# Turning blocks on TensorE in the one-pass 4-byte type

## The diff under test

The stationary operand, the identity and the PSUM output of every turn in the table are read and written as F32R instead of float32. New names are given to the same memory in that type. Three turns stay in float32: the conv vectors, `spread`, and the statistics of the convolution's norm. The identity is built in float32 and copied into an F32R tile by GpSimd. The first tile, the 16 meta rows, is turned in both types; a million times the difference is added to the low part of that tile (the factor is 1048576). This adds eight float32 turns, three small VectorE operations and one GpSimd copy at the start.

```diff
--- before.py
+++ after.py
@@ -90,7 +90,9 @@
         O0 = W0 + 16384
         Z0 = O0 + KT * T * 4
 
-        ident = at("ident", [P, P], C0)
+        ident_r = at("ident", [P, P], C0, F32R)
+        ident = ident_r[:].bitcast(F32)
+        ident_f = at("ident_f", [P, P], S0 + 2 * SLOT)
         ones_mean = at("ones_mean", [P, P], C0 + 512)
         NV = TAPS + 6
         conv_vec = at("conv_vec", [P, KT, NV], C0 + 1024)
@@ -225,6 +227,18 @@
         sq9e = at("sq9e", [P, D], O0 + 16384)
 
         PS = ctx.enter_context(nc.psum_tensor("PS", [P, 8, 512], F32))
+
+        exact = at("exact", [P, KT, META], S0 + 2 * SLOT + 1024)
+        x_stage_t = at("x_stage_t", [P, 4, D], O0, F32R)
+        silu_z_t = at("silu_z_t", [P, KT, T], O0, F32R)
+        rows3_t = [silu_z_t[:, :, c:c + P] for c in (400, 528, 656)]
+        k_decayed_t = at("k_decayed_t", [P, GH, P], S0 + 2 * SLOT, F32R)
+        v_rows_t = at("v_rows_t", [P, NX, D], O0, F32R)
+        score_t = [at(f"score_t{s}", [P, SEQ], A0 + 32768 + s * 4096, F32R) for s in range(4)]
+        first_score_t = [at(f"first_score_t{s}", [P, SEQ], S0 + SLOT + s * 4096, F32R) for s in range(2)]
+        normed7_t = [at(f"normed7_t{s}", [P, D], B0 + 8192 + s * 4096, F32R) for s in range(2)]
+        ff_acc_t = at("ff_acc_t", [P, NX, D], Z0, F32R)
+        p_stage_t = at("p_stage_t", [P, KT, D], O0, F32R)
 
         def banks(b, n, cols=None):
 
@@ -424,14 +438,14 @@
         def turn_row(src, rows, bank):
 
             for k in range(KT):
-                last = nc.tensor.transpose(blocks(bank)[:, k, 0:rows], src[0:rows, k * P:(k + 1) * P], ident[0:rows, 0:rows])
+                last = nc.tensor.transpose(blocks(bank)[:, k, 0:rows].bitcast(F32R), src[0:rows, k * P:(k + 1) * P], ident_r[0:rows, 0:rows])
             return last
 
 
         def turn_blocks(src, rows, bank):
 
             for k in range(KT):
-                last = nc.tensor.transpose(blocks(bank)[:, k, 0:rows], src[0:rows, k, :], ident[0:rows, 0:rows])
+                last = nc.tensor.transpose(blocks(bank)[:, k, 0:rows].bitcast(F32R), src[0:rows, k, :], ident_r[0:rows, 0:rows])
             return last
 
 
@@ -441,9 +455,10 @@
 
         def consts_pool(pool):
             own = Chain(pool_start)
-            own.step(pool, nc.gpsimd.memset(ident[:], 0.0))
-            own.step(pool, nc.gpsimd.affine_select(out=ident[:], in_=ident[:], compare_op=ALU.not_equal, fill=1.0, base=0,
+            own.step(pool, nc.gpsimd.memset(ident_f[:], 0.0))
+            own.step(pool, nc.gpsimd.affine_select(out=ident_f[:], in_=ident_f[:], compare_op=ALU.not_equal, fill=1.0, base=0,
                                              pattern=[[-1, P]], channel_multiplier=1))
+            own.step(pool, nc.gpsimd.tensor_copy(ident_r[:], ident_f[:]))
             own.step(pool, nc.gpsimd.memset(ones_mean[:], 1.0 / D))
 
         def inputs_sync(sp):
@@ -462,16 +477,20 @@
                 sp.dma_start(vec_rows[r0:r0 + m, :], src).then_inc(vec_in, 16)
 
         def inputs_tensor(pe):
-            pe.wait_ge(pool_start, 3)
+            pe.wait_ge(pool_start, 4)
 
             def turn(t):
                 pe.wait_ge(x_in[t % 4], 16 * (t // 4 + 1))
                 after(pe, part_lo, t - 1)
-                turn_row(x_stage[:, t % 4, :], TILES[t][1], 4 + 2 * (t % 2)).then_inc(turned, 1)
-
+                turn_row(x_stage_t[:, t % 4, :], TILES[t][1], 4 + 2 * (t % 2)).then_inc(turned, 1)
+
+            pe.wait_ge(x_in[0], 16)
+            for k in range(KT):
+                last = nc.tensor.transpose(blocks(0)[:, k, 0:META], x_stage[0:META, 0, k * P:(k + 1) * P], ident[0:META, 0:META])
+            last.then_inc(vec_turned, 1)
             for t in range(5):
                 turn(t)
-            pe.wait_ge(pool_start, 5)
+            pe.wait_ge(pool_start, 6)
             conv_chunk_products(pe, 0)
             turn(5)
             turn(6)
@@ -495,16 +514,28 @@
             unit_high(act, 1, 1)
             high(7)
             high(8)
-            act.wait_ge(vec_ready, 1)
+            act.wait_ge(vec_ready, 4)
             conv_chunk_left(act, 0)
             conv_chunk_left(act, 1)
 
         def inputs_vector(dve):
+            dve.wait_ge(part_hi, 1)
+            meta = slice(0, META)
+            nc.vector.tensor_tensor(xl[:, :, meta], blocks(4)[:, :, meta], xh[:, :, meta].bitcast(F32), ALU.subtract).then_inc(vec_ready, 1)
+            dve.wait_ge(vec_turned, 1)
+            nc.vector.tensor_copy(exact[:], blocks(0)[:, :, meta]).then_inc(vec_ready, 1)
+            dve.wait_ge(vec_ready, 2)
+            nc.vector.tensor_tensor(exact[:], blocks(4)[:, :, meta], exact[:], ALU.subtract).then_inc(vec_ready, 1)
+            dve.wait_ge(vec_ready, 3)
+            nc.vector.scalar_tensor_tensor(out=xl[:, :, meta], in0=exact[:], scalar=1048576.0, in1=xl[:, :, meta].bitcast(F32),
+                                           op0=ALU.mult, op1=ALU.add).then_inc(part_lo, 1)
             for t, (c0, n) in enumerate(TILES):
+                if t == 0:
+                    continue
                 dve.wait_ge(part_hi, t + 1)
                 nc.vector.tensor_tensor(xl[:, :, c0:c0 + n], blocks(4 + 2 * (t % 2))[:, :, 0:n],
                                         xh[:, :, c0:c0 + n].bitcast(F32), ALU.subtract).then_inc(part_lo, 1)
-            dve.wait_ge(vec_turned, 1)
+            dve.wait_ge(vec_turned, 2)
             nc.vector.tensor_copy(conv_vec[:].rearrange("p k r -> p (k r)"), PS[:, 3, 0:KT * NV]).then_inc(vec_ready, 1)
 
 
@@ -619,7 +650,7 @@
             for half in range(2):
                 cols = slice(half * P, (half + 1) * P)
                 pool.wait_ge((raw_ready, p_in)[half], 16)
-                high, done, low = ((pool_start, 4, pool_start), (unit_hi, 1, unit_ready))[half]
+                high, done, low = ((pool_start, 5, pool_start), (unit_hi, 1, unit_ready))[half]
                 nc.gpsimd.tensor_copy(wh[0][:, :, cols], raw[:, :, cols]).then_inc(high, 1)
                 pool.wait_ge(high, done)
                 nc.gpsimd.tensor_tensor(wl[0][:, :, cols], raw[:, :, cols], wh[0][:, :, cols].bitcast(F32), ALU.subtract).then_inc(low, 1)
@@ -920,7 +951,7 @@
             def turn(t):
                 pe.wait_ge(h1_done, t + 1)
                 after(pe, part_lo, t, H1)
-                turn_blocks(rows3[t % 3], TILES[t][1], turn_bank3(t)).then_inc(turned, 1)
+                turn_blocks(rows3_t[t % 3], TILES[t][1], turn_bank3(t)).then_inc(turned, 1)
 
 
             def bank_of(t):
@@ -1287,7 +1318,7 @@
             pe.wait_ge(kdec_ready, c + 1)
             pe.wait_ge(z_min, c + 1)
             for h in range(GH):
-                last = nc.tensor.transpose(PS[0:n, 0, h * P:(h + 1) * P], k_decayed[:, h, 0:n], ident[:])
+                last = nc.tensor.transpose(PS[0:n, 0, h * P:(h + 1) * P].bitcast(F32R), k_decayed_t[:, h, 0:n], ident_r[:])
             last.then_inc(kt_done, 1)
 
         R_STEPS = 3 * KT
@@ -1654,6 +1685,10 @@
 
             return v_rows[:, 1 + j % 2, :]
 
+        def normed5_t(j):
+
+            return v_rows_t[:, 1 + j % 2, :]
+
         def gla_out_sync(sp):
             sp.wait_ge(pair_done, 2 * NX)
             load_unit(sp, U_GR + 2)
@@ -1687,12 +1722,12 @@
             def turn_gla(j):
                 pe.wait_ge(gla_ready, NX + j + 1)
                 after(pe, gla_lo, j)
-                turn_row(v_rows[:, j, :], P, 4).then_inc(gla_turned, 1)
+                turn_row(v_rows_t[:, j, :], P, 4).then_inc(gla_turned, 1)
 
             def turn(j):
                 pe.wait_ge(n5_done, j + 1)
                 after(pe, part_lo, j, N5)
-                turn_row(normed5(j), P, 6).then_inc(turned, 1)
+                turn_row(normed5_t(j), P, 6).then_inc(turned, 1)
 
             pe.wait_ge(early_ready, EARLY)
             pe.wait_ge(r_left, 2 * EARLY)
@@ -1962,6 +1997,10 @@
 
             return (i + 2) // 2
 
+        def score_t_of(s):
+
+            return first_score_t[s] if s < 2 else score_t[s % 4]
+
         def score_of(s):
 
             return first_score[s] if s < 2 else score[s % 4]
@@ -2047,7 +2086,7 @@
                 after(pe, prob_kept, min(s, SPLIT))
                 for kb in range(i + 1):
                     b = kb if kb < a else 4 + kb - a
-                    last = nc.tensor.transpose(blocks(4)[:, b, :], score_of(s)[:, block_cols(kb)], ident[:])
+                    last = nc.tensor.transpose(blocks(4)[:, b, :].bitcast(F32R), score_t_of(s)[:, block_cols(kb)], ident_r[:])
                 last.then_inc(prob_turned, 1)
 
             def values(p):
@@ -2348,7 +2387,7 @@
             def turn(j):
                 pe.wait_ge(n7_done, j + 1)
                 after(pe, part_lo, j, N7)
-                turn_row(normed7[j % 2], P, 6).then_inc(turned, 1)
+                turn_row(normed7_t[j % 2], P, 6).then_inc(turned, 1)
 
             def mix_products(q, e, halves=(0, 1)):
 
@@ -2998,8 +3037,8 @@
             pe.wait_ge(combined, comb_at(FPAIRS - 3, 5))
             for k in range(2):
```

(6 more changed lines are left out.)

## The computation

```python
h = concat(meta, x)                                   # 16 + 1024 rows of 1024
u = h @ conv_w_in + conv_b_in;  a, ga, z = split(u, 3)
c = depthwise_conv(a * sigmoid(ga), w_dw, 31 taps)
h = layer_norm(alpha * h + (silu(layer_norm(c)) * silu(z)) @ conv_w_out)
q, k, v, r, a1 = split(h @ gla_w_in)                  # then the scan over chunks of S and o
S = exp(b_last) * S + (k * exp(b_last - bc)).T @ v
h = layer_norm(alpha * h + (rms(o) * silu(r)) @ gla_w_out)
x = rms(h) @ w_in_2                                   # attention with forget gates, and pooling
p = softmax(q @ k.T + cumulated forget, causal);  mix = p @ v
h = h + rms(mix_normed @ w_out_2)
h = h + rms((silu(rms(h) @ w_gate) * (rms(h) @ w_up)) @ w_down)
out = h + sigmoid(h @ w_ple_gate) * rms(p_2 @ w_ple_proj)
```

## Baseline

| | before |
|---|---|
| median of three executions | 2149.73 us |
| the profiled execution | 2150.18 us, its span 2148.4 us |
| TensorE matmul busy | 2121.4 us (99%) |
| VectorE, ScalarE, GpSimd busy | 1266.9, 810.8, 1035.1 us |
| chain that ended last, TensorE's share | 88% |
| mean granted TensorE clock | 1.00 |

### One profiled run, no edit

One profiled execution on the slowest core, in us unless ns is written; L12 is line 12 of the kernel. 1 busy time (PEld: TensorE's weight loads), 2 busy tenths in 40 slices (PEclk: granted clock), 3 DMA queues, 4 the chain that ended last, 5 costly groups with the idle time before them and its releaser, 6 DMA issues.

```text
span 2148.4 us, 31642 instructions
## 1 busy us (share of the span) xinstructions
PE 2121.4 (99%) x12176; PEld 1832.5 (85%) x12176; DVE 1266.9 (59%) x1674; ACT 810.8 (38%) x1324; POOL 1035.1 (48%) x722
## 2 busy tenths in 40 slices
PE   8999999999999999999999999999999999999999
PEld 8999978899999998888787778878888888888787
DVE  3899988900059976630016545866666666666854
ACT  3454554112158742210226754342222222222453
POOL 3789941132257755022295631165556555555700
PEclk9999999999999999999999999999999999999999
DMA  4111123411100023221302022111111111111421
GB/s 159 42 40 40 61 79 89 135 47 40 40 21 1 2 99 131 85 70 40 118 1 85 2 99 108 49 40 54 53 59 42 55 49 59 58 39 49 177 73 55
DMA packets 128729, 136.65 MB, mean 64 GB/s; under 512 B 7054, under 2 KB 113294, under 8 KB 128492
## 3 DMA queue, kind: packets, MB, share of 16 engines
q1 hardware_dynamic: 128620, 135.11, 19.1%
HBM read 118.29 MB, written 16.81 MB: 63 GB/s over the span
## 4 chain that ended last, share of the span: by engine, by line
PE 88%; DVE 4%; POOL 3%; issue 3%; ACT 2%; DMA 1%; POOLq 0%; ACTq 0%; DVEq 0%
PE PS L377 47%; PE PS L2678 18%; PE PS L2010 3%; POOL side_sum L608 2%; PE PS L2050 2%; PE PS L2021 2%; PE PS L2063 2%; PE PS L427 2%; PE PS L416 2%; PE PS L2391 2%; PE PS L1309 1%; PE PS L1342 1%; PE PS L1723 1%; POOL wl L353 1%; PE PS L399 1%
## 5 line engine op out<-in xcount | busy, mean ns | idle before, releaser
L2877 DVE TENSOR_TENSOR ff_acc<-ff_acc,PS 128x512 f32<-128x512 f32 x320 | 216.2, 685 | 185.6 <-PE PS L377 185.0
L377 PE MATMUL PS<-xh,wh 128*128 128x352 f32 (+2 forms) x944 | 288.3, 337 | 1.1 <-ACT silu_z L563 1.1
L377 PE MATMUL PS<-xl,wh 128*128 128x352 f32 (+2 forms) x944 | 286.4, 335 | 0.0
L377 PE MATMUL PS<-xh,wl 128*128 128x352 f32 (+2 forms) x944 | 285.9, 334 | 0.0
L2593 POOL TENSOR_TENSOR xl<-raw,xh 128x512 fp32r<-128x512 f32 x120 | 164.4, 1378 | 136.6 <-ACT xh L2730 136.6
L660 DVE SCALAR_TENSOR_TENSOR PS<-glu,conv_vec,PS 128x1040 f32<-128x1040 f32 (+2 forms) x196 | 228.4, 1231 | 1.1
L377 PE MATMUL PS<-wh,xh 128*128 128x256 f32 (+1 forms) x712 | 208.1, 316 | 1.8 <-ACT r_silu L1615 0.9
L377 PE MATMUL PS<-wl,xh 128*128 128x256 f32 (+1 forms) x712 | 206.8, 314 | 0.0
L377 PE MATMUL PS<-wh,xl 128*128 128x256 f32 (+1 forms) x712 | 206.3, 313 | 0.0
L377 PEld LDWEIGHTS PS<-xh,wh 128*128 128x128 f32 x944 | 175.3, 189 | 9.1 <-issue 1.3
L377 PEld LDWEIGHTS PS<-xl,wh 128*128 128x128 f32 x944 | 174.9, 188 | 8.0
(11 more groups left out here) (455 smaller groups left out, 4972.9 us busy)
## 6 DMA issues: line engine op xcount, KB each, us to landing
rows<-h_rows SPq DMA_DIRECT2D x24, 512.0 KB, 3.3
dn_raw<-in_w_ffn_down_dram SPq DMA_DIRECT2D x22, 512.0 KB, 3.5
raw<-in_gla_w_in_dram SPq DMA_DIRECT2D x10, 1024.0 KB
raw<-in_w_ffn_gate_dram SPq DMA_DIRECT2D x20, 512.0 KB
raw<-in_w_ffn_up_dram SPq DMA_DIRECT2D x20, 512.0 KB
raw<-in_conv_w_in_dram SPq DMA_DIRECT2D x16, 512.0 KB, 7.4
raw<-in_w_in_dram SPq DMA_DIRECT2D x8, 1024.0 KB
h_rows<-rows SPq DMA_DIRECT2D x16, 512.0 KB, 2.6
```

The source lines that it names most:

```text
L377: last = nc.tensor.matmul(out_of(c, cn), s, x[:, c0:c0 + cn], start=n == 0 and m == 0, stop=n == len(terms) - 1 and m == 2)
L2877: nc.vector.tensor_tensor(x, x, PS[:, dn_bank(p, n), :], ALU.add).then_inc(dn_left, 1)
```

## A guess before measuring

TensorE was taken to bound the kernel where the change acts; 14 us in the dense stages, 9 in the attention, 1 in the scan and 0 at the start gave 24 us, so 2126 us, 2114 to 2150 in 8 of 10 cases.

## Timing with the edit

The kernel needs nearly the same time, 0.49% less.

| | before | after |
|---|---|---|
| median of four executions each | 2149.32 us | 2138.95 us |
| ratio after to before, 95% interval | | 0.9951 [0.9936, 0.9966] |
| the profiled execution, and its span | 2150.18, 2148.4 us | 2138.82, 2137.1 us |
| TensorE matmul busy | 2121.4 us | 2107.7 us |
| mean granted TensorE clock | 1.000 | 0.998 |

The change makes the kernel faster by 0.5%, 10.4 us by the medians and 11.3 us by the spans. The forecast was 24 us.

A forecast was written before the change was run, and what follows sets the result against it.

The forecast's parts named there:

- I expect the turn's short load to stay ... 65 ns, 44 ns saved a turn: Every turn on TensorE: the short load goes with the turn, not the type, so 109 ns becomes 65 ns.
- strongest way to the other side: Turns take the F32R product's longer load, about 118 ns each, time near 2156 us; chance of slower overall 0.14.
- 344 turns in the dense stages save 15 us, and I count 14: Dense stages, TensorE-bound: 344 shorter turns save 15 us, of which 14 us counted.
- 288 in the attention could save 12.7 us, of which I count 9: Attention: 288 turns could save 12.7 us; 9 counted, as exponentials and copies then wait less far behind.
- 32 in the scan, 1 us: GLA scan: 32 shorter turns save 1 us.
- At the start ... 0: Kernel start: transfers, ScalarE and VectorE set the pace; added turns and small operations eat the gain, 0 us.

The follow-up runs named there:

- the trace with the measured batches: The changed kernel plus, behind TensorE's last product, batches of 32 turns or products of one kind and 240 turns of each type; F32R turn 84.7 ns, float32 106.6 ns.

## Looking back

### Why the forecast of 24 us was wrong

**Measured, and its main cause.** The kernel got faster by 10.4 us (2149.32 to 2138.95) because a turn of 128 x 128 in the one-pass type comes 83 ns behind the last one instead of 109: sixteen take 1.49 us instead of 1.91. Most of it arrives in the attention, whose 288 turns shortened it from 134.7 to 127.7 us; with the attention's turns alone in F32R the kernel took 2144.14 us against 2150.59 beside it. It got faster by 10.4 us and not by 24 because the F32R turn is held up by the load of its 128 stationary columns, at 85 ns.

**The step that failed: "I expect the turn's short load to stay ... 65 ns, 44 ns saved a turn".** The direction and the mechanism of the gain were right: the stream does go from two clocks a column to one (with 16 stationary and 128 streamed columns, 106.6 ns in float32 and 60.0 ns in F32R). The size of the term was wrong, 26 ns instead of 44. The forecast took the load of the F32R turn to be that of the float32 turn, 65 to 70 ns by eight turns of 16 columns. Measured in batches of 32, the float32 turn comes every 65.3 ns when it streams only 16 columns, so its load takes no more than that, but the F32R turn comes every 85.6 ns; at 128 streamed columns it comes every 84.7 ns. So the new turn is bound by its stationary operand, and halving the stream uncovered that. The forecast's strongest way to the other side had named this very part: the turn takes over the longer load of an F32R product and costs 118 ns. A plain F32R product of 128 columns does come every 110 ns. The truth lies between the two: the type lengthens the turn's load, but not to that of a product. The measured 2138.95 us lies within the stated 2114 to 2150 only because that range reached down to no gain at all; the sum in its middle was twice what came.

The Trainium skill, TensorE: Matmul & The Clock Gate, section LDWEIGHTS (loading the stationary operand), puts a load at its columns over 1.2, which for 128 is 107 ns. The plain F32R product agrees (110 ns); the turns do not (65 ns in float32, 85 in F32R), and the measurement decides. The same page, section Back-to-back issue gap, gives about 81 ns for a pair of load and matmul of 128 columns in a real kernel, which is near the 84.7 ns of the F32R turn and not near the 110 ns of the plain F32R product.

**"344 turns in the dense stages save 15 us, and I count 14".** These are the turns of rows, in blocks of eight between products, and the 16 of the embedding. They gave 5.2 us: 0.4 in the norm after the first layer, 2.9 in the GLA output, 1.2 and 1.1 in the two later row stages, and -0.4 around the embedding. Between products a block of eight took 0.79 us and takes 0.64, so a turn there saves 19 ns and not 26, and the block of 16 columns takes 0.15 us longer; by that they could give 6.2 us. The step also had a second fault, that all dense stages are bound as the one it looked at. In the stage behind the first layer both engines were full at once: TensorE was busy for 69.75 of 69.80 us, and VectorE, busy for 65.56, needed 7.93 us for each token tile, before and after. Of 1.05 us (eight blocks at 0.15, less the one of 16 columns), 0.4 arrived and TensorE's idle time grew from 0.05 to 0.81 us. At the embedding the turns' 0.42 us went into a longer wait for VectorE, which grew from 1.02 to 1.85 us; the other 0.4 us of it come from VectorE's own operation on `ffl`, which started as long behind the turns as before, 1.40 us, and took 1.67 us instead of 1.27. Why it took longer is not shown: with float32 turns at the embedding it took 1.27 us in one trace and 1.56 in two.

**"288 in the attention could save 12.7 us, of which I count 9".** 7.0 us came. The size of a turn was too large and the share that arrives too small, and the two errors partly cancel, which is luck: nearly all of what the turns give arrives (7.5 us by 26 ns), since ScalarE's exponentials and VectorE's copies had room, busy for 94.5 and 81.0 of 127.7 us.

**"32 in the scan, 1 us".** 0.5 us came, of 0.8 by 26 ns.

**"At the start ... 0".** 0.2 us came. The first product starts 0.61 us earlier (13.68 to 13.07), but the clock rises 1.5 us later (16.7 to 18.2), and that much longer at half clock costs 0.75 us, which gives it back.

**What the forecast did not have: the clock.** In the profiled execution the granted clock fell to half twice, for about 3.4 us each, behind stretches in which TensorE had gaps: it was busy for 7.66 us of the 9 from 1238 us on (85%), and for 2.65 of the 4.5 from 2000 us on (59%), with the 1.85 us wait in it. In the traced execution of before the like stretches were at 8.62 of 10 (86%) and 3.48 of 4.5 (77%), and the clock stayed. The fall behind the attention costs 1.1 us: from the last turn there to the rows of the mix it is 32.42 to 32.45 us in the four traces with a fall and 31.33 and 31.35 us in the two without. The one at the embedding costs 0.1 us at most: with a fall that stretch takes 18.41 to 18.52 us, in two kernels with float32 turns there and no fall 18.38 and 18.40. In six traces of six kernels the falls in these two places stand exactly where the turns ahead are F32R. Yet that shorter turns bring them about is not shown: all four executions of the change had a mean clock of 0.997 or 0.998, but so did four of the twelve executions of the kernel before that ran beside the experiments, and putting 40 float32 turns back took the falls out of one trace, while three of its five executions still had a mean clock of 0.998. As the fall that costs something costs 1.1 us, it is no main part of the missing 13.6.

**The sum by what was measured.** With 26 ns in the attention, the scan and the embedding and 0.15 us for a block of eight elsewhere, 664 turns can save 14.6 us. Of these did not arrive: 0.7 us behind the first layer, 0.3 in the scan, 0.5 in the attention, 0.1 in the last row stage, and 0.8 around the embedding, nearly all of it the wait; the GLA output gave 0.5 us more than its blocks. That leaves 12.7 us. Stretches without turns took 0.7 us (GLA gate, where TensorE's wait for ScalarE's `r_silu` grew from 0.9 to 1.4 us) and 1.1 us (behind the attention, with the fall), and gave 0.3 (feed-forward) and -0.1 (end); the start gave 0.2. That is 11.3 us, the difference of the spans.

### What to carry to other kernels

A matmul has two floors, its stream and its load, and a faster type can lower one and raise the other: before halving the stream, find what the load costs in the new type, by a batch that streams few columns. The distance between starts is the price; the recorded length of a load was 137 ns where a turn came every 65 ns and 134 ns where it came every 85. What a shorter instruction saves in a long row (26 ns) is not what it saves in a short block between others (19 ns), so read it in the place where it stands. And a TensorE that is 99% busy in a stage may have another engine just as full beside it: look for the engine whose timeline repeats with one fixed period and no gaps. Last, what a fall of the clock costs is read from the stretch around it, and not from its length: 1.1 us in one place and 0.1 in the other, of the same 3.4 us at half clock.

### What the runs showed of the hardware that was not expected

- A turn in float32 costs two clocks a streamed column (106.6 ns at 128) and is indifferent to its stationary columns; in F32R it costs about 85 ns for 128 stationary columns, whether it streams 16, 64 or 128 (85.6, 87.5 and 84.7). For 16 streamed columns the float32 turn is the faster one, 65.3 against 85.6 ns.
- Turns by themselves hold the clock: 240 F32R turns in 20.65 us and 240 float32 ones in 26.12 us ran at a granted clock of 1.00. The Trainium skill, TensorE: Matmul & The Clock Gate, Part 4: PE-mode transpose, says that turns do not count as busy in the same way for the clock; this trace shows no such thing for turns in a row, at 2.4 GHz when they begin.
- Short falls of the granted clock, about 3.4 us at the lower level, come in a kernel whose TensorE is 99% busy, and not in the same places each time: the trace with the measured batches has two at 809 and 829 us that the trace of the change does not have. By the mean granted clock they come and go between executions of the kernel before as well: its four executions at 0.997 or 0.998 took 2152.1 us on average, the eight at 0.999 or 1.000 took 2149.8.
- The clock column can miss the lower level: at the start of five of the six traces it reads 1.00 while products of 352 columns come every 0.29 us, and every 0.16 us some microseconds later; in the sixth it reads 0.51 for the slow pace and 1.00 for the fast one.
